# Cached keys go through a block-layout scratch in DRAM, and VectorE transposes them in place of TensorE

### What is the reference?

```python
def stick_breaking_block(q_blk, q_pos, k, v, k_pos, bias):
    z = (jnp.einsum('bqhd,bkhd->bhqk', q_blk, k) * (SB_HEAD_DIM ** -0.5) + bias[None, :, None, None])
    mask = k_pos[None, :] < q_pos[:, None]
    log_not = jnp.where(mask, jax.nn.log_sigmoid(-z), 0.0)
    between = lax.cumsum(log_not, axis=3, reverse=True) - log_not
    a = jnp.where(mask, jnp.exp(jax.nn.log_sigmoid(z) + between), 0.0)
    return jnp.einsum('bhqk,bkhd->bqhd', a, v)
...
def gather_past(cache, l):
    rows = cache[:, :, l][page_table]
    return rows.reshape(rows.shape[0], rows.shape[1] * rows.shape[2], SB_HEADS, SB_HEAD_DIM)
```

### Which lines change?

During the first half's projection, SP copies each of the 128 key pages by page number from DRAM to a scratch `k_blocks` in DRAM. The copy lays every page out so that transposing each 32x32 block on VectorE gives the keys with the head dimension on the partitions, with dimension and block in an order that the queries and new keys (`qs`, `ks`) are now loaded in too. In the key rounds, pages are loaded from `k_blocks`; VectorE transposes two pages with one instruction, straight from the page buffer into `k_turned`. TensorE's transposes, their PSUM banks and both engines' copies go; the score multiplication reads `k_turned` with a stride. ScalarE in place of VectorE moves the logits out of PSUM and adds the bias. The yielded times of all other streams are unchanged.

```diff
+            def key_blocks():
+                yield -1.0
+                sp.wait_ge(f.E("mm2"), STREAMED_MM)
+                sp.dma_start(table[:].rearrange("o (p b) -> o p b", b=N_B), page_table.rearrange("b (o p) -> o p b", o=1), allow_slow_non_contiguous=True).then_inc(E("blocks"), 16)
+                for n in range(N_B // 4 * page_table.shape[1]):
+                    gi, p = divmod(n, page_table.shape[1])
+                    yield 12.0 + 14.6 * n
...
+                    numbers = page_numbers(nc, table, gi, p, cache_k.shape[0])
+                    for b in range(4):
+                        sp.dma_start(k_blocks[4 * n + b].rearrange("(i t) (s d) -> (t s) i d", i=4, d=P),
+                                     cache_k[bass.ds(numbers[b], 1)].rearrange("g k (i d) -> (g k) i d", d=P)).then_inc(E("blocks"), 16)
...
+            sp.wait_ge(E("blocks"), 16 + 16 * N_B * page_table.shape[1])
...
+def page_numbers(nc, table, gi, p, count):
+    at = p * N_B + 4 * gi
+    return nc.values_load_multi_w_load_instructions(
+        table[0:1, at:at + 4], engines=[mybir.EngineType.SP], min_val=0, max_val=count - 1,
+        skip_runtime_bounds_check_because="a page table's entries are page numbers")[1]
...
-            sp.dma_start(qs[:], q_cols.rearrange("c p n -> p c n")).then_inc(E("q_cols_in"), 16)
+            for i in range(4):
+                sp.dma_start(qs[rows_in(i)], q_cols[i].rearrange("(c r) n -> r c n", r=R)).then_inc(E("q_cols_in"), 16)
...
                     for b in range(4):
-                        src = (cache_k if keys else cache_v)[bass.ds(numbers[b], 1)]
-                        sp.dma_start(page[:, n % SLOTS, b:b + 1, :], src.rearrange("g p n -> p g n")).then_inc(E(f"page_in{n % SLOTS}"), 16)
+                        if keys:
+                            sp.dma_start(page[:, n % SLOTS, b], k_blocks[4 * n + b]).then_inc(E(f"page_in{n % SLOTS}"), 16)
+                        else:
+                            sp.dma_start(page[:, n % SLOTS, b:b + 1, :], cache_v[bass.ds(numbers[b], 1)].rearrange("g p n -> p g n")).then_inc(E(f"page_in{n % SLOTS}"), 16)
...
-            def turn_keys():
...
-                            for c in range(4):
-                                mm = nc.tensor.transpose(pk[(4 * n + b) % 3][:, c], page[:, n % SLOTS, b, c * P:(c + 1) * P], ident[:])
-                            mm.then_inc(E(f"k_turned{e}"), 1)
+            def keys_of(n, b, c):
+                return k_turned[n % 2][:, b, :, rows_in(c)].rearrange("p s t -> p t s")
...
-                        products(flat(pz[r % 2])[:, 0:P], gi, lambda b, c: k_turned[(PAGES * gi + p) % 2][:, b, c])
+                        pe.wait_ge(E("k_turned"), 2 * (PAGES * gi + p) + 2)
+                        products(flat(pz[r % 2])[:, 0:P], gi, lambda b, c: keys_of(PAGES * gi + p, b, c))
...
-            pe.wait_ge(E("q_ready"), G)
-            pe.wait_ge(E("masks_out"), 1)
-            interleave(invert(), advance(), gates(), prepare(), scores(), turn_keys(), values())
+            interleave(invert(), advance(), gates(), prepare(), scores(), values())
...
-            def key_copies():
...
-                        nc.scalar.activation(k_turned[n % 2][:, 2 * half], pk[(4 * n + 2 * half) % 3][:], ACT.Copy).then_inc(E("k_copied0"), 1)
+            def logits():
...
+                    nc.scalar.activation(ex[:, gi, p * P:p * P + keys], flat(pz[r % 2])[:, 0:keys], ACT.Identity, bias=row_bias[:]).then_inc(E("z_out"), 1)
...
-            def key_copies():
+            def turn_keys():
                 for n, (gi, p) in enumerate(KEY_ROUNDS):
                     for half in range(2):
-                        yield key_time(gi, p) + DVE_AT["key_copies"][half]
+                        yield key_time(gi, p) + DVE_AT["turn_keys"][half]
                         if half == 0 and n >= 2:
                             dve.wait_ge(E("z_mm"), turned_free(n))
-                        dve.wait_ge(E("k_turned1"), 2 * n + half + 1)
-                        nc.vector.tensor_copy(k_turned[n % 2][:, 2 * half + 1], pk[(4 * n + 2 * half + 1) % 3][:]).then_inc(E("k_copied1"), 1)
-            def logits():
...
-                    nc.vector.tensor_scalar(ex[:, gi, p * P:p * P + keys], flat(pz[r % 2])[:, 0:keys], row_bias[:], None, ALU.add).then_inc(E("z_out"), 1)
+                        if half == 0:
+                            dve.wait_ge(E(f"page_in{n % SLOTS}"), page_count(n))
+                        two = slice(2 * half, 2 * half + 2)
+                        nc.vector.transpose(k_turned[n % 2][:, two].rearrange("p b c n -> p (b c n)"),
+                                            page[:, n % SLOTS, two].rearrange("p b n -> p (b n)")).then_inc(E("k_turned"), 1)
```

More of the change, by code:

```diff
@@ L1666, in results, with first_half @@
             self.nc.vector.tensor_copy(self.o_ring[:, m % 4], self.pb).then_inc(self.E("o_done"), 1)
-def first_half(nc, x, norms, ffn_gu, ffn_d, h1, w_in, conv_w, state_conv, sb_bias, drams, o_nat, ab, ident, hid_rows, kept, mask_rows, same_rows):
+def first_half(nc, x, norms, ffn_gu, ffn_d, h1, w_in, conv_w, state_conv, sb_bias, drams, o_nat, ab, ident, hid_rows, kept, mask_rows, same_rows,
+               page_table, cache_k, k_blocks):
     N = NT + 1
@@ L1719, in first_half @@
         FIRST_AT = (-2.1, -2.0, -1.4, -1.3)
+        table = m.at("table", 105184, [1, page_table.shape[1] * N_B], I32)
         masks, same = m.at("masks", 70240, [P, 1 + SMALL, P]), m.at("same", 70240 + 512 * (1 + SMALL), [T_S, T_S])
@@ L1738, in gains @@
                 yield -75.0
-                sp.dma_start(g_post[:], norms[1].partition_broadcast(P)).then_inc(E("gains_in"), 16)
-                sp.dma_start(g_pre[:], norms[2].partition_broadcast(P)).then_inc(E("gains_in"), 16)
+                sp.dma_start(g_post[:], norms[1].partition_broadcast(P)).then_inc(E("g_in"), 16)
+                sp.dma_start(g_pre[:], norms[2].partition_broadcast(P)).then_inc(E("g_in"), 16)
+            def key_blocks():
[5 more added lines that the diff above has]
+                    yield 12.0 + 14.6 * n
+                    if n == 0:
+                        sp.wait_ge(E("blocks"), 16)
+                    numbers = page_numbers(nc, table, gi, p, cache_k.shape[0])
+                    for b in range(4):
+                        sp.dma_start(k_blocks[4 * n + b].rearrange("(i t) (s d) -> (t s) i d", i=4, d=P),
+                                     cache_k[bass.ds(numbers[b], 1)].rearrange("g k (i d) -> (g k) i d", d=P)).then_inc(E("blocks"), 16)
             def load_x(i):
@@ L1763, in _ @@
             interleave(f.load_steps(sp), f.load_last(sp), gains(), store_h1(), store_masks(), project.load_weights(sp, f), project.load_small(sp, E("stored")), attend.load(sp),
-                       project.store_columns(sp), project.store_rows(sp), attend.store(sp))
+                       project.store_columns(sp), project.store_rows(sp), attend.store(sp), key_blocks())
             sp.wait_ge(E("stored"), 16 * (N + 2))
+            sp.wait_ge(E("blocks"), 16 + 16 * N_B * page_table.shape[1])
             project.wait_stores(sp)
@@ L1856, in norms_out @@
                 yield -40.0
-                dve.wait_ge(E("gains_in"), 32)
+                dve.wait_ge(E("g_in"), 48)
                 nc.vector.tensor_scalar(g_post[:], g_post[:], 0.5, None, ALU.mult).then_inc(E("gain_scaled"), 1)
@@ L2343 @@
 WEIGH_AT = (0.0, 4.03)
-PE_AT = {"invert": (0.15, 1.33, 3.63, 3.99, 5.68, 6.54, 7.4, 3.16, 8.54, 8.81, 11.04, -8.81), "advance": (8.78, 13.13, 15.62, 17.51), "gates": (-43.46,), "prepare": (-11.29, -9.32, -8.2, -6.08, -3.83, -1.65), "scores": (2.45,), "turn_keys": (0.27, -12.67), "values": (0.05, 1.58, -30.63)}
-ACT_AT = {"chain": (0.39, 3.41, 5.61, 7.0, 8.66, 10.05, -15.22), "advance": (4.41, 13.94), "gates": (-30.77, -41.18), "norms": (1.8, 3.3), "prepare": (-11.03, -9.42, -6.95, -35.25, -4.14, -2.8), "key_copies": (-0.12, 0.18), "weigh": (4.28, 11.47, 19.75), "weights": (0.21, -27.8), "head_norms": (24.61, 27.8)}
-DVE_AT = {"chain": (1.78, 4.08, 6.31, 7.59, -3.32, 9.05, -26.25, 10.9), "advance": (8.78, 15.6, 19.33), "gates": (-45.59, -26.31, -16.57), "norms": (2.18, 4.76), "prepare": (-10.62, -20.88, -5.18, -3.84, -1.84, -27.46), "key_copies": (0.33, -3.45), "logits": (2.42,), "weigh": (6.1, 13.38, 19.37, -26.87), "keep": (2.15,), "finish": (26.05, 30.08, 22.45, 25.02)}
+PE_AT = {"invert": (0.15, 1.33, 3.63, 3.99, 5.68, 6.54, 7.4, 3.16, 8.54, 8.81, 11.04, -8.81), "advance": (8.78, 13.13, 15.62, 17.51), "gates": (-43.46,), "prepare": (-11.29, -9.32, -8.2, -6.08, -3.83, -1.65), "scores": (2.45,), "values": (0.05, 1.58, -30.63)}
+ACT_AT = {"chain": (0.39, 3.41, 5.61, 7.0, 8.66, 10.05, -15.22), "advance": (4.41, 13.94), "gates": (-30.77, -41.18), "norms": (1.8, 3.3), "prepare": (-11.03, -9.42, -6.95, -35.25, -4.14, -2.8), "logits": (2.42,), "weigh": (4.28, 11.47, 19.75), "weights": (0.21, -27.8), "head_norms": (24.61, 27.8)}
```

(69 more changed lines are left out.)

1 line of the change is left out of this document (removed).

### What does the profiler show before the change?

One profiled execution on the slowest core, in us unless ns is written; L12 is line 12 of the kernel. 1 busy time (PEld: TensorE's weight loads), 2 busy tenths in 40 slices (PEclk: granted clock), 3 DMA queues, 4 the chain that ended last, 5 costly groups with the idle time before them and its releaser, 6 DMA issues. The chain is left out here.

```text
span 2361.5 us, 47384 instructions
## 1 busy us (share of the span) xinstructions
PE 2272.0 (96%) x18644; PEld 2019.1 (86%) x18644; DVE 1644.3 (70%) x2774; ACT 1057.1 (45%) x1919; POOL 48.9 (2%) x108
## 2 busy tenths in 40 slices
PE   7999999999999999999969999899999999999998
PEld 7999999987879888888858866578999999997786
DVE  7766766656885487677657898657676766655886
ACT  7322222234554667566645555435522323233453
POOL 0000000000000100000010001010000000000000
PEclk9999999999999999999979999899999999999999
DMA  5343333365463233233258878723243432437454
GB/s 161 103 137 117 108 128 102 116 214 187 134 187 108 63 75 69 54 59 74 37 153 294 277 254 310 235 79 118 59 159 102 130 121 87 151 116 237 128 166 153
DMA packets 356274, 328.40 MB, mean 139 GB/s; under 512 B 103929, under 2 KB 264057, under 8 KB 356112
## 3 DMA queue, kind: packets, MB, share of 16 engines
q1 hardware_dynamic: 356112, 326.16, 44.5%
HBM read 254.63 MB, written 71.47 MB: 138 GB/s over the span
## 5 line engine op out<-in xcount | busy, mean ns | idle before, releaser
L1242 PE MATMUL a_q<-a_uh,a_p_hi 128*128 128x352 f32 x672 | 233.6, 348 | 0.6 <-ACT a_xp L1333 0.6
L1244 PE MATMUL a_q<-a_uh,a_p_lo 128*128 128x352 f32 x672 | 216.6, 322 | 0.0
L1243 PE MATMUL a_q<-a_ul,a_p_hi 128*128 128x352 f32 x672 | 216.1, 322 | 0.0
L1242 PEld LDWEIGHTS a_q<-a_uh,a_p_hi 128*128 128x128 f32 x672 | 126.6, 188 | 23.5 <-issue 21.6
L1243 PEld LDWEIGHTS a_q<-a_ul,a_p_hi 128*128 128x128 f32 x672 | 127.1, 189 | 0.1
L1244 PEld LDWEIGHTS a_q<-a_uh,a_p_lo 128*128 128x128 f32 x672 | 126.2, 188 | 0.0
L884 PE MATMUL c_q<-c_b_hi,c_a_hi 128*128 128x512 f32 x264 | 105.4, 399 | 3.9 <-DVE c_a_lo L783 3.0
L884 PE MATMUL a_q<-a_b_hi,a_a_hi 128*128 128x512 f32 x264 | 103.7, 393 | 3.2 <-DVE a_a_lo L783 3.0
L885 PE MATMUL c_q<-c_b_hi,c_a_lo 128*128 128x512 f32 x264 | 104.7, 396 | 0.0
L886 PE MATMUL c_q<-c_b_lo,c_a_hi 128*128 128x512 f32 x264 | 104.6, 396 | 0.0
L886 PE MATMUL a_q<-a_b_lo,a_a_hi 128*128 128x512 f32 x264 | 102.9, 390 | 0.0
(11 more groups left out here) (735 smaller groups left out, 7635.9 us busy)
## 6 DMA issues: line engine op xcount, KB each, us to landing
b_page<-in_cache_k SPq DMA_DIRECT2D x128, 256.0 KB, 4.2
b_page<-in_cache_v SPq DMA_DIRECT2D x128, 256.0 KB, 4.3
a_w_raw<-in_ffn_gu SPq DMA_DIRECT2D x44, 512.0 KB, 5.1
c_w_raw<-in_ffn_gu SPq DMA_DIRECT2D x44, 512.0 KB, 5.0
a_a_raw<-hid_rows SPq DMA_DIRECT2D x66, 256.0 KB, 2.7
c_a_raw<-hid_rows SPq DMA_DIRECT2D x66, 256.0 KB, 2.7
a_p_raw<-in_w_in SPq DMA_DIRECT2D x28, 512.0 KB, 4.2
a_raw_d<-in_ffn_d SPq DMA_DIRECT2D x11, 1024.0 KB, 5.0
```

The lines of the kernel that those rows point to most:

```text
L1242: nc.tensor.matmul(self.pm[at % 2][:, 0:TB], wh, self.uh[t][:, c], start=(c == 0), stop=False)
L1243: nc.tensor.matmul(self.pm[at % 2][:, 0:TB], wh, self.ul[t][:, c], start=False, stop=False)
L1244: mm = nc.tensor.matmul(self.pm[at % 2][:, 0:TB], wl, self.uh[t][:, c], start=False, stop=(c == KC - 1))
```

### How long did it take before?

| | before |
|---|---|
| time, median of 3 runs | 2365.65 us (2363.71 to 2371.7) |
| profiled execution: time / span | 2363.2 us / 2361.5 us |
| TensorE busy | 2272.0 us (96%) |
| VectorE busy | 1644.3 us (70%) |
| ScalarE busy | 1057.1 us (45%) |
| moved by DMA | 328.40 MB, mean 139 GB/s |

### What happened to the run time?

The edit hardly moved the run time (+0.17%).

The changed kernel takes 2368.97 us (median), before 2365.23 us beside it: the ratio is 1.0017, with a 95% interval of 1.0010 to 1.0024. It is 0.17% slower. The profiled execution has a span of 2368.0 us, before 2361.5 us.

The account below looks back on a forecast made before the run. TensorE was taken to bound the key rounds, then VectorE: 149.8 us busy plus 24.6 gives about 174, taking 184 to 194 of 200 us. Of that 6 to 16 us gain it took 8: 2357 us, range 2335 to 2380.

Parts of the forecast that it names:

- a gain of 8 us: Key rounds of the cached-attention stage: the gain taken from an estimated 6 to 16 us, giving 2357 us; faster had chance 0.47.
- within 0.3%: Whole kernel: the case that the time stays within 0.3% of before, chance 0.21, beside faster 0.47 and slower 0.32.
- The score reads: put at nothing: Score products on TensorE in the key rounds: the forecast names no cost for reading the turned keys.
- Its sum for TensorE: Key rounds: 512 key transposes leave TensorE, -68.3 us; over the two stretches it falls from 172.5 to about 104 us.
- That TensorE sets the pace, and then VectorE: Key rounds: TensorE bounds before; afterwards VectorE does, and most of TensorE's 68 us turns into waits on VectorE.
- VectorE's sum: Key rounds: VectorE gains 78 us of transposes, loses 42.4 us of PSUM copies and 11.1 us of logits' add: +24.6 us.
- The gain of 6 to 16 us: Key rounds: VectorE's 174 us, at 90 to 95% full, would take 184 to 194 of 200 us.
- run 90: Not a follow-up run: VectorE assumed to run 90 to 95% full in the key rounds, 174 us taking 184 to 194.
- That the copies are hidden: First half: 128 page copies of 256 KB expected hidden, with DMA engines 30% busy and TensorE 194.4 of 200 us.
- The way that it might be slower: Key rounds: chunk-chain steps queue behind 1.2 us transposes, VectorE reaches only 82%, stage grows 12 us to 2378 us; slower 0.32.

### Why was the prediction wrong?

The forecast was a gain of 8 us, 2357 us; measured were 2369.0 us, 3.7 us or 0.17% slower than before (0.10% to 0.24%). That lies in the forecast's range, 2335 to 2380 us, which was wide enough for either sign; the case that came, within 0.3%, had been given a chance of 0.21.

**The main cause.** The change freed TensorE of work that the key rounds waited for only in small part, and it made the work that stayed on TensorE slow. The score products now read their keys with a stride and took 74.3 us instead of 34.6 us. With these reads alone mended the changed kernel took 2361.4 us, 7.6 us less and 0.17% faster than before (0.06% to 0.27%): the slow reads decide the sign. The rest of the change could gain little. Taking 372 of the 512 transposes off TensorE in the kernel before, with nothing added, made it only 8.0 us faster, and the 76.5 us of transposes that VectorE took over filled it: it went from 125.4 to 147.1 us busy in 161 us of key rounds, and with half of its transposes left out the changed kernel took 2353.0 us, 16.0 us less.

**From the forecast to the measured time.** Between a gain of 8 us and a loss of 3.7 us lie 11.7 us. The slow reads are 7.6 us of it. The copies of the key pages, added to the kernel before by themselves, cost 2.2 us. The last 1.9 us are not attributed and are within what the medians can tell.

**The score reads: put at nothing.** This step of the forecast failed. Its sum for TensorE was the transposes' 68.3 us off and nothing else, though the change has TensorE read `k_turned` with neighbouring elements 128 elements, 512 bytes, apart. The shortest product in the trace took 395 ns, before 272 ns; with runs of 32 neighbouring elements 269 ns. So 39.7 of the 68.3 us came back as slower products. The Trainium skill, "SBUF — State Buffer", section "Door 1: The DMA port swizzle", says that consecutive accesses within one line of 16 bytes go at full bandwidth, and that an access which crosses to a new line pays; it gives no price for a product. The trace agrees as far as these three numbers go; no other stride was run.

**That TensorE sets the pace, and then VectorE.** The forecast took TensorE's busy share, 92% in the key rounds, for the pace, and VectorE for the limit afterwards. The first half is wrong: with 372 of the 512 transposes gone the kernel gained 8.0 us, a small part of the about 50 us that these transposes took. Part of what left came back through the clock: its granted share in the key rounds fell from 0.94 to 0.83, a score product took 313 ns instead of 276 ns, and TensorE's busy time fell by 21.7 us only. The second half is right in the main: with the reads mended and 38.3 us of transposes that nothing needs put on TensorE, the time stayed (2361.9 against 2361.4 us; by the ratios to before 0.13% slower, with overlapping intervals). But VectorE is not the only limit. Leaving out half of its transposes gained 16.0 us for 33 us of its busy time, mending the reads 7.6 us for 27.6 us of TensorE's, and both together 23.3 us.

**VectorE's sum.** Right. Forecast were +24.6 us, 78 us of transposes against 53.5 us of copies and logits; measured are +21.7 us busy in the key rounds, and 1.23 us for a transpose that was estimated at 1.22 us.

**The gain of 6 to 16 us.** The forecast took VectorE's busy time from 1200 to 1400 us, added 24.6 us to get 174 us, and had it run 90 to 95% full: 184 to 194 us in place of 200 us. The share was right, 91%, and the window was not. Those 200 us hold some 39 us without key rounds, which lasted from 1218 to 1379 us. There VectorE was busy 125.4 us; with 24.6 us more that is 150 us, and at 90 to 95% it needs 158 to 167 us, against 161 us before. On the right window the forecast's own numbers gave from 3 us of gain to 6 us of loss; measured were 161.4 us, and 157.8 us with the reads mended. Without the slow reads and the cost of the copies the change would be worth about 6 us (an estimate from the runs above: 3.7 - 7.6 - 2.2), so that the 8 us were nearer than this working deserved, by luck.

**That the copies are hidden.** Nearly. The copies added to the kernel before cost 2.2 us (0.00% to 0.19%): TensorE waits once, 2.4 us, for a small transfer that is issued 3.7 us later than before, because SP, the engine that issues the transfers, has four copies to issue ahead of it, 2.72 us. The forecast looked at the busy share of the DMA engines, 30%, and not at what waits behind the copies in the issuing engine's order.

**The start of the stage.** Not foreseen: the queries and new keys need eight issues in place of two, and the first key page is issued 8.7 us after the stage begins instead of 6.7 us (8.5 to 8.7 us in the five profiles with the eight issues, 6.6 to 6.7 us in the three with two). It is not shown that this costs anything: the first score product starts at 1234.0 us before and at 1234.1 us after, since the first key transpose starts 2.5 us ahead of it, before 6.1 us. From that product to the last move of logits it took 144.8 us before, 150.1 us in the changed kernel and 146.4 us with the reads mended.

**The way that it might be slower.** The forecast's rival was that the chain of delta-rule chunks queues behind the long transposes, so that VectorE reaches only 82% and the stage grows by 12 us. VectorE reached 91%, and the reads and copies above account for the loss. Whether the chain was held up behind the transposes as well was not run by itself.

**What stays open.** With three quarters of the transposes gone from the kernel before, TensorE and VectorE were at most 80% busy in the key rounds and the DMA engines 83%, and the rounds still took 157.7 of 160.6 us, in a profiled execution 5.1 us over the median. The waits there go round between the transposes on TensorE, the copies on ScalarE and VectorE and the fixed order of the streams; no run separates these. The change left the times that set this order as they were, and no run tries others.

### What carries over to other kernels?

Before moving work from a busy engine to another, add the moved work to the other engine's busy time in just the stretch where it will lie, start-up and tail cut off: here 78% and 15% more made a new limit, not room. A high busy share says that an engine has much work, not that the stage waits for it; leaving the work out in a short run tells what it is worth before the new path is built. When a new layout makes a matrix product read its operand with a stride, price the read, or give the rearranging to an engine that moves the result anyway: here ScalarE took it at no cost (365 ns for a move, 367 ns without). Copies that run in the background still take the issuing engine's time: look at which transfer stands behind them.

### What did the runs show of the hardware?

- A transpose of 32x32 blocks on VectorE, 128x1024 f32 in SBUF, takes 1.23 us, about what an elementwise operation on two tiles of its width took (1.22 us), or 154 ns for each 128x128. TensorE's transposes took 68.3 us for 512, or 133 ns each, with the copies out of PSUM on top. The Trainium skill, "VectorE: DVE Perf Modes", section "The three transpose paths", gives 311 ns for a single 128x128 in bf16 on VectorE. The trace agrees for f32, 311 ns before and 316 ns after. From 0.31 us for 128 columns and 1.23 us for 1024, a part of about 0.18 us that does not grow with the width is an estimate.
- With less to do TensorE was granted a lower clock in these key rounds, and what was left cost more: 0.94 of full speed on average before, 0.83 with 372 of the 512 transposes gone, 0.75 with all of them gone and the reads in runs (a score product 276, 313 and 344 ns). With 38.3 us of transposes added to the last it rose to 0.88 (296 ns).
- The issue of a 256 KB copy from DRAM to DRAM in pieces of 512 bytes took SP about 0.68 us (2.72 us for four). The copy landed 4.1 us after its issue (median), about as fast as a page's load into SBUF, 4.2 us before the change.
